# Transposing h on TensorE, preparing the spatial tables earlier, and lending two buffers to the weights in a hybrid decoder trunk

### What does this kernel compute?

```python
def layer(x, buf, start_pos, ...):
    h = rmsnorm(x, g_pre_mix)
    z = h @ w_in                                   # 1024 -> 4608
    a, u, v, ga, gb = split(z, [512, 1024, 1024, 1024, 1024])
    ya, new_buf = pool_mixer(a, buf, start_pos, w_pg, pool_scale)
    yb, v_rows = spatial_gating(gelu(u), gelu(v), w_s, b_s, ln_g, ln_b)
    m = sigmoid(ga) * (ya @ w_ba) + sigmoid(gb) * (yb @ w_bb)
    x = x + rmsnorm(m @ w_out, g_post_mix)
    f = square(relu(rmsnorm(x, g_pre_ffn) @ w_up)) @ w_down   # 1024 -> 4096 -> 1024
    x = x + rmsnorm(f, g_post_ffn)
    return x, new_buf, v_rows
```

### Which lines change?

Four parts. The tiles of h from the second phase on are transposed by TensorE (eight 128x128 transpositions through the bank `B_AUX`, copied to `hT` by ScalarE) at a step "t" that comes two or four steps after "h"; the DMA transpositions of the SyncE queue are gone. The pieces of the preparation stand at groups 2, 4, ... 18 of the phase instead of 8, 14, ... 56. Two more weight places lie over the staging tiles and over `Cm` and `Cs`; they are used in the first channel phase of a layer, and in the second up to the first half of down, and are given back before the preparation. In the Strassen part, `c11(0)` on VectorE stands before the subtraction of the weights, and the other `c11` before the subtraction on A11.

```diff
-NSLOT = 4
+NSLOT = 6
+STAGE_SLOT, C_SLOT = 4, 5
+def h_pitch(q):
+    return 2 if is_ffn(q + 1) else 1
+def t_lag(q):
+    return 4 if is_ffn(q) and is_ffn(q + 1) else 2
...
-    return n + 2 + 6 + 2 * (n - 1) + 4 + 2 * n
+    return n + 2 + 6 + 2 * (n - 1) + 3 + h_pitch(p - 1) * (n - 1) + t_lag(p - 1) + 1
...
-        first, pitch = (3, 2) if p == 0 else (8, 6)
+        first, pitch = (3, 2) if p == 0 else (2, 2)
...
+def lendable(p, name, s):
+    return p % 6 == 3 or (p % 6 == 4 and (name == "up" or s < 4))
...
+        if p % 6 == 3:
+            held[STAGE_SLOT] = held[C_SLOT] = None
...
-            slot = min(range(NSLOT), key=lambda i: -1 if held[i] is None else rank[SLABS[held[i]]])
+            usable = range(NSLOT if lendable(p, *name) else STAGE_SLOT)
+            slot = min(usable, key=lambda i: -1 if held[i] is None else rank[SLABS[held[i]]])
...
+        wslot += [stages[:, 0:2048].bitcast(BF16), Cms[:, :].bitcast(BF16)]
...
+            if part_name == "t":
+                return part(q, s - t_lag(q), "h")
...
             def transpose_h(serial):
                 q = serial % NH
-                pv = ps[B_T][:, :].bitcast(BF16).rearrange("p (c t) -> p c t", c=8)
+                pv = ps[B_T if serial < 17 else B_AUX][:, :].bitcast(BF16).rearrange("p (c t) -> p c t", c=8)
                 if serial > 0:
                     hT_wait(pe, serial - 1)
+                if serial >= 17:
+                    pe.wait_ge(dve_aux, n_aux[0])
+                    last_T[0] = serial
                 pe.wait_ge(dve_h, serial + 1)
...
+                        elif makes_h(p - 1):
+                            i = part(p - 1, s, "t")
+                            if i is not None:
+                                transpose_h(h_serial(p - 1, i))
...
+                i = part(q, s, "t")
+                if i is not None:
+                    copy_h(h_serial(q, i))
...
+                    c11(0)
                     b11, b12 = slab_wait("dn", 4 * c), slab_wait("dn", 4 * c + 2)
...
                     v.tensor_tensor(out=b11, in0=b12, in1=b11, op=ALU.subtract).then_inc(dve_T1, 1)
-                    c11(0)
+                    for j in range(1, K):
+                        c11(j)
                     v.wait_ge(dve_S3, made)
                     v.tensor_tensor(out=A11, in0=s1, in1=A11, op=ALU.subtract).then_inc(dve_S2, 1)
-                    for j in range(1, K):
-                        c11(j)
...
-                if (p == 0 and k == 3) or (prep_layer(p) and (name, s) == ("up", 0)):
+                if (p == 0 and k == 3) or (prep_layer(p) and (name, s) == ("up", 2)):
...
-                    if makes_h(q) and not is_ffn(q) and i:
-                        transpose_h(q, i - 1)
-                if makes_h(q):
-                    for i in range(n) if is_ffn(q) else (n - 1,):
-                        transpose_h(q, i)
```

More of the change, by code:

```diff
@@ L251 @@
 PUSHED = []
+LENT = {}
+LAST_LENT = {}
+def lendable(p, name, s):
+    return p % 6 == 3 or (p % 6 == 4 and (name == "up" or s < 4))
 def plan_slots():
@@ L265, in plan_slots @@
             SLABS.append((p, *name))
-            slot = min(range(NSLOT), key=lambda i: -1 if held[i] is None else rank[SLABS[held[i]]])
+            usable = range(NSLOT if lendable(p, *name) else STAGE_SLOT)
+            slot = min(usable, key=lambda i: -1 if held[i] is None else rank[SLABS[held[i]]])
+            if slot >= STAGE_SLOT:
+                if held[slot] is None:
+                    LENT[k] = p // 6
+                LAST_LENT[(slot, p // 6)] = k
             loads[slot] += 1
@@ L325, in build @@
         xin = [sb(f"xin{i}", [128, 1024], F32) for i in range(NX)]
-        stage = [sb(f"stage{i}", [128, 1024], F32) for i in range(3)]
+        stages = sb("stages", [128, 3072], F32)
+        stage = [stages[:, 1024 * i:1024 * (i + 1)] for i in range(3)]
         htok = [sb(f"htok{i}", [128, 1024], BF16) for i in range(NH)]
@@ L331, in build @@
         g_pre = sb("g_pre", [128, 1024], F32)
-        wslot = [sb(f"wslot{i}", [128, 4096], BF16) for i in range(NSLOT)]
+        wslot = [sb(f"wslot{i}", [128, 4096], BF16) for i in range(STAGE_SLOT)]
         B0 = R[:, 0:8 * TM].rearrange("p (c t) -> p c t", c=8)
@@ L348, in build @@
         WsT = sb("WsT", [128, 8, 128], BF16)
-        Cm = sb("Cm", [128, 8, 128], F32)
-        Cs = sb("Cs", [128, 8, 128], F32)
+        Cms = sb("Cms", [128, 2048], F32)
+        Cm, Cs = [Cms[:, 1024 * i:1024 * (i + 1)].rearrange("p (h t) -> p h t", h=8) for i in range(2)]
+        wslot += [stages[:, 0:2048].bitcast(BF16), Cms[:, :].bitcast(BF16)]
         ident = sb("ident", [128, 128], F32)
@@ L395, in build @@
         act_hT, dve_hT, dve_aux = sem("act_hT"), sem("dve_hT"), sem("dve_aux")
-        hT_in = [sem(f"hT_in{i}") for i in range(17)]
         act_sq0, act_ln0, act_rr0 = sem("act_sq0"), sem("act_ln0"), sem("act_rr0")
@@ L502, in slab_freed, with lent_back @@
             }[name]]
+        def lent_back(e, slot, l):
+            for free_sem, free_val in slab_freed(LAST_LENT[(slot, l)]):
+                e.wait_ge(free_sem, free_val)
         def slab_view(k):
@@ L553, in hT_wait @@
                 e.wait_ge(dve_hT, serial + 1)
-            elif serial < 17:
+            else:
                 e.wait_ge(act_hT, serial - 6 + 1)
-            else:
-                e.wait_ge(hT_in[serial % 17], 16 * (serial // 17))
         def htok_free(e, serial):
[L561 to L565, removed]
+            if serial >= NH:
+                e.wait_ge(pe_T, serial - NH + 1)
         def kind0(p):
@@ L579, in part @@
                 return 0 if not kind0(q) and s == base + 6 + 2 * (n - 1) + 2 else None
+            if part_name == "t":
+                return part(q, s - t_lag(q), "h")
             if part_name == "h" and not kind0(q):
-                first, pitch = base + 6 + 2 * (n - 1) + 3, 2
+                first, pitch = base + 6 + 2 * (n - 1) + 3, h_pitch(q)
             else:
@@ L604, in tensor_program @@
             n_aux = [0]
-            n_auxw = [0]
+            last_T = [0]
             def transpose_h(serial):
                 q = serial % NH
-                pv = ps[B_T][:, :].bitcast(BF16).rearrange("p (c t) -> p c t", c=8)
+                pv = ps[B_T if serial < 17 else B_AUX][:, :].bitcast(BF16).rearrange("p (c t) -> p c t", c=8)
                 if serial > 0:
                     hT_wait(pe, serial - 1)
+                if serial >= 17:
+                    pe.wait_ge(dve_aux, n_aux[0])
+                    last_T[0] = serial
                 pe.wait_ge(dve_h, serial + 1)
@@ L623, in aux_free @@
                     pe.wait_ge(dve_aux, n_aux[0])
+                if last_T[0]:
+                    hT_wait(pe, last_T[0])
                 n_aux[0] += 1
@@ L1293, in prep @@
                     v.wait_ge(bsb_in, 16 * (l + 1))
+                    if l:
+                        lent_back(v, C_SLOT, l - 1)
                     v.tensor_tensor(out=Cm[:, h0:h0 + 4, :], in0=pa, in1=bsb[:, h0:h0 + 4, :], op=ALU.add).then_inc(dve_aux, 1)
@@ L1689, in gpsimd_program @@
                         pool.wait_ge(free_sem, free_val)
+                elif k in LENT:
+                    lender = LENT[k]
+                    if SLOT[k] == STAGE_SLOT:
+                        pool.wait_ge(svs_out, 16 * (lender + 1))
+                        pool.wait_ge(sps_out, 256 * (lender + 1))
+                        pool.wait_ge(dve_svs, lender + 1)
+                    else:
+                        pool.wait_ge(dve_sp, 16 * 3 * (lender + 1))
                 pool.dma_start(out=slab_view(k), in_=slab_source(k)).then_inc(slab_in[SLOT[k]], 16)
@@ L1718, in store_x @@
                 sp.dma_start(out=x_dst(tile_no(q, i)), in_=oT[:, i, :]).then_inc(x_out[i], 16)
[L1720 to L1725, removed]
             def rows(half):
@@ L1743, in prep_loads @@
                     sp.wait_ge(dve_svs, l)
+                    lent_back(sp, STAGE_SLOT, l - 1)
                 sp.dma_start(out=stage[0][:].rearrange("p (h s) -> p h s", h=8),
@@ L1822, in sync_program @@
                     sp.wait_ge(dve_svs, DEPTH)
+                    lent_back(sp, STAGE_SLOT, DEPTH - 1)
                 sp.wait_ge(x_out[i], 16 * stores(LAST - 3, i))
```

### Where does the old version spend its time?

The page is one execution under the profiler, slowest core; times in us unless marked ns, Lnnn a source line. Parts: engine busy times, 40 slices in busy tenths (PEclk is TensorE's granted clock), DMA queues, the critical chain, the costliest instruction groups (busy, mean ns, idle before and its releaser), DMA issues.

```text
span 3797.2 us, 62552 instructions; the slowest of 8 cores (3762.6 to 3797.2 us)
## 1 busy us (share of the span) xinstructions
PE 3576.5 (94%) x20825; PEld 2024.9 (53%) x20825; DVE 2210.5 (58%) x4134; ACT 1298.3 (34%) x2617; POOL 320.3 (8%) x374
## 2 busy tenths in 40 slices
PE   6999899998999999999899998999989999999997
PEld 3555554545455565454545556545544555654563
DVE  4654845465665484656565647455657475645564
ACT  3443341413234344142223433413223244342332
POOL 1000000010100000001000000000100000000000
PEclk9999999998999999999999999999999999999999
DMA  9689898989887989898988799999897979997896
GB/s 168 113 146 170 166 168 143 180 121 184 122 151 132 175 170 167 151 182 125 175 139 150 128 168 184 163 143 185 138 166 131 159 131 164 181 185 114 169 162 137
DMA packets 550599, 589.08 MB, mean 155 GB/s; under 512 B 140068, under 2 KB 500948, under 8 KB 550224
## 3 DMA queue, kind: packets, MB, share of 16 engines
q0 software_dynamic: 371232, 379.15, 69.0%
q1 hardware_dynamic: 179056, 205.94, 23.0%
HBM read 858.38 MB, written 75.49 MB: 246 GB/s over the span
## 4 chain that ended last, share of the span: by engine, by line
PE 70%; DMA 11%; DVE 11%; issue 7%; ACT 1%; DVEq 1%; POOL 0%; SPq 0%; ACTq 0%; POOLq 0%
PE ps L881 20%; PE ps L716 19%; PE ps L843 10%; PE ps L872 6%; PE ps L863 5%; DMA wslot<-w_down 4%; PE ps L793 3%; DMA wslot<-w_bb 3%; PE ps L853 3%; PE ps L805 2%; DMA xin<-yp 2%; DMA hT<-htok 2%; DVE ps L1575 1%; DVE oT L1247 1%; DMA wslot<-w_in 1%
## 5 line engine op out<-in xcount | busy, mean ns | idle before, releaser
L881 PE MATMUL ps<-hT,wslot 128*128 128x384 bf16 (+1 forms) x6144 | 963.2, 320 | 3.5 <-ACT R L1121 3.0
L881 PEld LDWEIGHTS ps<-hT,wslot 128*128 128x128 bf16 x6144 | 606.1, 99 | 353.0 <-issue 11.9
L1121 ACT ACTIVATE R<-ps 128x384 bf16<-128x384 f32 (+1 forms) x768 | 358.3, 472 | 777.0 <-PE ps L881 776.9
L716 PE MATMUL ps<-wslot,R 128*128 128x512 bf16 x2704 | 599.2, 382 | 13.5 <-DMA wslot<-w_down 13.5
L843 PE MATMUL ps<-hT,wslot 128*128 128x384 bf16 (+1 forms) x3072 | 533.8, 318 | 8.3 <-DVE R L1584 5.1
L1607 DVE TENSOR_TENSOR R<-R 128x384 bf16<-128x384 bf16 (+1 forms) x768 | 244.3, 343 | 345.7 <-ACT R L1121 344.8
L716 PEld LDWEIGHTS ps<-wslot,R 128*128 128x128 bf16 x2704 | 265.7, 98 | 336.6 <-issue 24.0
L843 PEld LDWEIGHTS ps<-hT,wslot 128*128 128x128 bf16 x3072 | 296.2, 98 | 171.0 <-issue 13.3
L1108 ACT ACTIVATE mixtmp<-ps 128x384 bf16<-128x384 f32 (+1 forms) x384 | 180.7, 473 | 553.4 <-PE ps L843 393.7
L863 PE MATMUL ps<-R,wslot 128*128 128x384 bf16 (+1 forms) x1536 | 267.9, 321 | 11.3 <-DMA wslot<-w_bb 11.3
L813 PE MATMUL ps<-hT,wslot 128*128 128x384 bf16 (+1 forms) x1536 | 265.2, 331 | 14.1 <-DVE R L1584 14.1
(11 more groups left out here) (148 smaller groups left out, 3752.3 us busy)
## 6 DMA issues: line engine op xcount, KB each, us to landing
wslot<-w_in POOLq DMA_DIRECT2D x108, 1024.0 KB, 11.3
wslot<-w_up POOLq DMA_DIRECT2D x96, 1024.0 KB, 14.5
wslot<-w_down POOLq DMA_DIRECT2D x96, 1024.0 KB, 11.1
yp<-oT SPq DMA_DIRECT2D x128, 512.0 KB, 8.8
xin<-yp SPq DMA_DIRECT2D x111, 512.0 KB, 11.0
wslot<-w_bb POOLq DMA_DIRECT2D x24, 1024.0 KB, 15.7
wslot<-w_out POOLq DMA_DIRECT2D x24, 1024.0 KB, 16.5
wslot<-w_ba POOLq DMA_DIRECT2D x12, 1024.0 KB, 9.2
```

What stands on the lines that cost most here:

```text
L716: last = pe.matmul(bank[:, 0:512], lhsT=lhs(k), rhs=rhs(k), start=begin and k == 0, stop=k == 7, skip_group_check=not begin)
L881: last = pe.matmul(bank[:, 0:N], lhsT=w[:, k, j % 4 * 128:(j % 4 + 1) * 128], rhs=hT[:, k, t0 + n0:t0 + n0 + N], start=k == 0, stop=k == 7)
L1121: act.activation(out=fT[:, j, n0:n0 + N], in_=bank[:, 0:N], func=AF.Relu).then_inc(act_up, 1)
```

### How fast was the old version?

| | before |
|---|---|
| median of 3 runs | 3796.89 us (3789.81 to 4250.09) |
| profiled execution | 3798.28 us, span of its slowest core 3797.2 us |
| TensorE matmul busy | 3576.5 us (94%) |
| TensorE weight load busy | 2024.9 us (53%) |
| VectorE busy | 2210.5 us (58%) |
| ScalarE busy | 1298.3 us (34%) |
| DMA | 589.08 MB on the core's queues, mean 155 GB/s |

### Did it help?

About level: a run takes 0.44% less time than it did.

| | before | after |
|---|---|---|
| median of 15 runs each | 3796.89 us | 3784.34 us |
| lowest run | 3783.16 us | 3775.57 us |
| ratio | | 0.9956, 95% interval 0.994 to 0.9972 |
| span of the profiled slowest core | 3797.2 us | 3782.0 us |

The ratio says that the change made the kernel faster by 0.44% of 3796.89 us, about 17 us.

A forecast was written before the change was run, and what follows sets the result against it. TensorE, busy 94% of the span, was taken to bound the kernel; 78 + 15 - 50 - 25 - 8 = +10 us, said as +3 us for other shrinking waits, gave 3,800 us, range 3,755 to 3,845 us.

The forecast's parts named there:

- the price of a transposition: First phase: 136 transpositions on TensorE take 11.1 us, 0.082 us each, taken as the full cost of each added one.
- Transpositions, forecast 78 us: From the second phase on, 119 tiles of h, eight transpositions each, add about 78 us to TensorE.
- New waits for h, forecast 15 us: TensorE newly waits for VectorE's h where VectorE is behind: 15 us added.
- Preparation, forecast 50 of 54.7 us: TensorE's waits on VectorE at the preparation, 27.2, 20.8 and 6.7 us: about 50 us come back by moving it earlier.
- Strassen part, forecast 25 of 38 us: Waits for VectorE's additions (24.5 us) and w_down (13.5 us): new order and two weight places return about 25 us.
- w_bb, forecast 8 us of 11.3: TensorE's waits on w_bb, 11.3 us: about 8 us come back with less DMA work.

### Why was the prediction wrong about the sign?

The forecast was 3,800 us, no measurable change, summed as 78 us of transpositions and 15 us of new waits against 50 us at the preparation, 25 us in the Strassen part and 8 us at the loads of w_bb (+10 us, said as +3 us). The kernel took 3784.34 us, 0.9956 of before (0.994 to 0.9972).

**The main cause of the outcome.** The change is two things of opposite sign. The transposition of h on TensorE costs 36.5 us net: with it alone given back to the DMA, and everything else of the change kept, the median span fell from 3761.7 us (8 cores) to 3725.2 us (6 cores). The early preparation and the weight places and order together gain some 53 us (3778.0, the median of the eight spans before, to 3725.2). The difference of the two is the 16 us between the medians of spans before and after (3778.0 and 3761.7), and agrees with the 17 us of the runs.

**The steps that failed: the price of a transposition, and waits priced by their idle time alone.** The first is a term of the wrong size. The forecast took a line's busy time divided by its count, 0.082 us, as the share that one transposition takes of TensorE. But the eight of a tile are busy for 0.61 us, and the next matmul starts 0.45 us after the first of them, so 119 tiles take some 54 us of the stream and not 78.

The second is a term that the sum did not have. Behind long waits of TensorE the granted clock stood at 1.2 instead of 2.4 GHz for a stretch: in the third up stage of the first layer the two longest waits, 8.0 and 9.5 us at the preparation, went with a mean clock of 0.89, against 1.00 in the first up stage, which has no wait. (Not behind every wait: with the early preparation alone that third up stage had waits of up to 3.2 us and a clock of 1.00.) On the slowest core TensorE was at half clock for 179.3 us before and 114.9 us after; matmuls ran in 126.6 and 85.8 us of these, the rest lies in the waits and is priced with them. Half of the 41 us less, 20 us, is what the clock gave back. The Trainium skill (TensorE: Matmul & The Clock Gate, Terms) prices throttled time at one minus the clock ratio, an estimate of 32 us for the 64 us less at half clock. The traces put 20 of these 32 us on running matmuls; the other 12 us would count waits twice.

Term by term, on the slowest core of each kernel:

- Transpositions, forecast 78 us: some 54 us, as above (the busy time of their line, which the forecast had priced, grew by 73.2 us). The three first up stages, which have five tiles each and no wait, agree: together they grew by 6.7 us (249.6 to 256.3), 0.45 us a tile.
- New waits for h, forecast 15 us: 22.0 us in 6 waits of up to 4.3 us. In the first layer they come at the transpositions in the second and third up stages, and the mean clock in the second fell from 0.98 to 0.95; that stage grew from 87.9 to 96.5 us.
- Preparation, forecast 50 of 54.7 us: TensorE's waits for VectorE at it fell from 56.6 us (27.2 + 20.8 + 6.7, and 1.9 at Cs) to 18.4 us, so 38 us. One of them, 6.7 us, lies in the first phase, which the change does not touch, and should not have been counted. The reason given, that VectorE was late there because it had been held up by the DMA transposition, holds only in part. With the preparation moved alone and the DMA transpositions kept, these waits fell to 21.7 us all the same, and on one core the third up stages of layers 1 to 3, which hold the preparation, shortened by 42.7 us (279.9 to 237.2), of which 20 us were given back in the third down stages behind them (189.1 to 209.3). With the preparation put back at its late groups, but no DMA transpositions, TensorE still waited 17.7 us in 3 waits at one of its lines, and the kernel took 10 us more than the change.
- Strassen part, forecast 25 of 38 us: the waits fell to 4.4 + 3.5 us, 30 us less, and the down stages shortened by 43 us in layers 1 to 3 (233.6 + 245.6 to 218.0 + 218.0), clock included. The cause was wrongly named: the forecast gave it to the new order and the lent places. With both undone the stages still took 72.5 us. In the changed kernel it is the removal of the DMA transpositions that cures them; with those kept, places and order cure them just as well (218.0 and 218.9 us). Both were seen with the early preparation in place.
- w_bb, forecast 8 us of 11.3: 11.0 us remain. Taking the DMA transpositions away moved this wait by 0.3 us.

With the measured waits and the transpositions at 54 us the sum is 54 + 22 - 38 - 30 - 0 = +8 us. TensorE's other waits fell by 1 us together (all that its list holds fell from 206.2 to 158.9 us), and the clock's 20 us bring the sum to -13 us; the span of the slowest core fell by 15.2 us. Each of the two steps decides the sign: without the clock the sum is +7 us, and with the transpositions at 78 us it is +11 us. Nothing else in the matmuls changed: without the transpositions, and with half clock counted at half, they took 3504 to 3509 us of TensorE on each core with complete records, before, after, and with the transpositions back on the DMA. That the measured time lay inside the range that was stated is in part luck, since the single terms were off by 5 to 24 us either way and partly cancel.

**Why the transposition on TensorE does not pay.** It does cure the lateness of w_down and much of that of VectorE, but the other parts are enough without it: with h transposed by DMA VectorE went on waiting 183.2 us for it, and the kernel was faster all the same. TensorE's wait for the weights that VectorE subtracts in the Strassen part grew without it, but only from 3.5 to 16.5 us. What remains of its account is some 54 us of the stream of the engine that sets the end, and 22 us of waits, against some 20 us saved in the third down stages (207.9 to 187.8) and a part in the mixing stages, which grew by 11 us for 46 tiles. The Trainium skill (VectorE: DVE Perf Modes, Rules for kernel authors) advises TensorE for a 128x128 transposition where PSUM will do as its destination; here TensorE was busy 94% of the span and the DMA way was the faster by 36.5 us, so the measurement decides against it in this kernel.

**What stays open.** Why w_down came late with DMA transpositions under way, by their bytes or by their place in a queue, was not tried. Nor was what the places and the order each bring beside DMA transpositions; together they bring some 43 us there, from about 3768 us with the early preparation alone to 3725.2 us. No run had the transpositions on TensorE alone, or the places and the order alone. The stages of the early preparation alone could be read on two cores only.

### What carries over to other kernels?

Price a wait of the engine that bounds the kernel by its idle time and by the clock it loses behind it: compare the mean granted clock of the stage with a stage that has no wait, and count the low clock only where matmuls run. Price work that is added to a busy engine by the time from its start to the start of what follows, not by its busy time. When a change has several parts that cure the same wait, undo each one alone and the cheap ones together; a part that costs the bounding engine some 54 us may be curing what a moved instruction cures for nothing. A wait that another engine has (here VectorE, 183 us at a DMA) costs something only where the bounding engine waits behind it.

### What did the runs show of the hardware?

- Eight transpositions of 128x128 bf16 in a stream of matmuls were busy for 0.61 us, but the next matmul started 0.45 us after the first, so each took 0.056 us of TensorE's stream at full clock. With the transposition by DMA, a tile of 128x1024 took 18.0 us in the median from issue to landing beside the weights' stream, as the trace of the kernel with DMA transpositions shows:

```profile
DMA to landing us min/median/max: 3.1/18.0/24.1
```

- The first and second down stages have a floor: 72.3 to 72.7 us with TensorE busy all the time at a clock of 1.00, in nearly all of these stages of the variants that cured them.
- The granted clock was low within waits as well as behind them: of 179.3 us at half clock on the slowest core before, matmuls ran in 126.6 us.
